# Attention over pairs of heads: where the values' products of the pair behind stand in TensorE's order

**Profile.** One profiled execution on the slowest core, in us unless ns is written; L12 is line 12 of the kernel. 1 busy time (PEld: TensorE's weight loads), 2 busy tenths in 40 slices (PEclk: granted clock), 3 DMA queues, 4 the chain that ended last, 5 costly groups with the idle time before them and its releaser, 6 DMA issues. The chain is left out here.

```text
span 3633.1 us, 54015 instructions
## 1 busy us (share of the span) xinstructions
PE 3359.9 (92%) x18718; PEld 2574.8 (71%) x18718; DVE 2545.8 (70%) x4107; ACT 2111.5 (58%) x3387; POOL 600.8 (17%) x304
## 2 busy tenths in 40 slices
PE   9999989699969999998799999899989996999996
PEld 5445668588758764877588888787648775888885
DVE  2996755799672366663898988622766638889896
ACT  2663651588732475552577877523755535778785
POOL 0012100132221002000133433110020001333341
PEclk9999999799989999999899999999999997999998
DMA  4000012777351101013899999511010128999996
GB/s 150 24 1 1 2 65 77 295 278 272 126 202 42 47 17 37 1 59 140 317 399 388 392 392 386 189 42 47 2 53 1 53 112 321 389 389 397 385 396 223
DMA packets 118514, 645.81 MB, mean 178 GB/s; under 512 B 17600, under 2 KB 20416, under 8 KB 66112
## 3 DMA queue, kind: packets, MB, share of 16 engines
q1 hardware_dynamic: 97888, 569.00, 40.0%
q0 software_dynamic: 15984, 58.20, 5.5%
q10 hardware_dynamic: 4464, 16.25, 1.1%
HBM read 581.02 MB, written 62.39 MB: 177 GB/s over the span
## 5 line engine op out<-in xcount | busy, mean ns | idle before, releaser
L3500 DVE TENSOR_TENSOR low_ring<-raw_ring,high_ring 128x2048 fp32r<-128x2048 f32 x384 | 861.4, 2285 | 63.9 <-ACT high_ring L3432 63.9
L3432 ACT ACTIVATE high_ring<-raw_ring 128x2048 fp32r<-128x2048 f32 x384 | 713.8, 1932 | 67.3 <-PEq L141 67.3
L3371 PE MATMUL ps<-high_ring,x_high 128*128 128x512 f32 x1024 | 405.4, 396 | 3.8 <-DVE x_low L3508 1.6
L3373 PE MATMUL ps<-high_ring,x_low 128*128 128x512 f32 x1024 | 399.2, 390 | 0.0
L3372 PE MATMUL ps<-low_ring,x_high 128*128 128x512 f32 x1024 | 398.9, 390 | 0.0
L3335 POOL DMA_INDIRECT residual<-out_e,add_to x32 | 292.7, 9148 | 264.3 <-ACT out_e L3463 226.8
L3371 PEld LDWEIGHTS ps<-high_ring,x_high 128*128 128x128 f32 x1024 | 192.2, 188 | 54.8 <-issue 13.9
L3373 PEld LDWEIGHTS ps<-high_ring,x_low 128*128 128x128 f32 x1024 | 192.2, 188 | 41.1
L3372 PEld LDWEIGHTS ps<-low_ring,x_high 128*128 128x128 f32 x1024 | 192.4, 188 | 38.1
L3371 PE MATMUL ps<-high_ring,h_high 128*128 128x512 f32 x512 | 202.7, 396 | 0.0
L3372 PE MATMUL ps<-low_ring,h_high 128*128 128x512 f32 x512 | 199.6, 390 | 0.0
(11 more groups left out here) (524 smaller groups left out, 7810.2 us busy)
## 6 DMA issues: line engine op xcount, KB each, us to landing
raw_ring<-in_expert_units SPq DMA_DIRECT2D x384, 1024.0 KB, 7.6
raw_experts<-in_expert_units SPq DMA_DIRECT2D x16, 3072.0 KB, 11.6
expert_out<-out ACTq DMA_DIRECT2D x31, 512.0 KB, 2.6
qk_body<-residual SPq DMA_DIRECT2D x16, 512.0 KB, 6.4
mix<-in_w_turned SPq DMA_DIRECT2D x16, 512.0 KB, 3.6
qk_tail<-in_w_out SPq DMA_DIRECT2D x8, 1024.0 KB, 7.8
mix<-residual SPq DMA_DIRECT2D x16, 512.0 KB, 3.3
residual<-mix SPq DMA_DIRECT2D x16, 512.0 KB, 2.6
```

What stands on the lines that cost most here:

```text
L3371: nc.tensor.matmul(ps[:, bank, :], left_high, high, start=first, stop=False)
L3373: return nc.tensor.matmul(ps[:, bank, :], left_low, high, start=False, stop=final)
L3432: nc.scalar.activation(w_high[:, n % RING, :], raw[n % UNITS], ACT.Copy).then_inc(high_ready, 1)
L3500: nc.vector.tensor_tensor(w_low[n % UNITS], raw[n % UNITS], w_high[:, n % RING, :].bitcast(F32), ALU.subtract).then_inc(low_ready, 1)
```

**Timings so far.**

| what | us |
|---|---|
| median of three runs | 3630.42 |
| profiled execution, its own time | 3634.87 |
| its span in the trace | 3633.1 |
| 440 to 470 us, sparse pairs of 5 and more chunks: TensorE busy / VectorE / ScalarE | 30.00 / 23.23 / 20.81 |
| 470 to 490 us, mostly seven-chunk pairs | 20.00 / 14.21 / 13.41 |
| 490 to 520 us, the last pairs | 26.41 / 15.17 / 14.93 |
| 1290 to 1330 us, neighbourhood pairs, first layer | 40.00 / 32.67 / 29.83 |

**Computes.**

```python
# first block, queries of 128 (chosen keys in the kernel: a mask over all keys up to the query's block)
logits = jnp.einsum('bthd,btkd->bthk', qb, k_sel).astype(jnp.float32) * (dh ** -0.5)
logits = jnp.where(valid[:, :, None, :], logits, -jnp.inf)
p = jax.nn.softmax(logits, -1).astype(v.dtype)
return jnp.einsum('bthk,btkd->bthd', p, v_sel)
...
# second block, per row of the grid
s = jnp.einsum('bchd,brcjhd->bhcrj', q_row, k_win).astype(jnp.float32) * scale
s = s + bias[None].astype(jnp.float32)
p = jax.nn.softmax(s.reshape(B, NA_HEADS, GRID_W, wh * ww), axis=-1)
return jnp.einsum('bhcrj,brcjhd->bchd', p, v_win)
```

**Modification.** TensorE's order alone is changed. The values of the pair behind come directly behind the scores, ahead of the remaining groups of probabilities. The instructions, their sizes and all waits stay as they are.

```diff
@@ -381,9 +381,9 @@
                 turn_probs(p, range(min(2, groups[p])))
                 if p + 3 < N:
                     score(p + 3)
-                turn_probs(p, range(2, groups[p]))
                 if p >= 1:
                     values(p - 1)
+                turn_probs(p, range(2, groups[p]))
             back(N - 3)
             back(N - 2)
             values(N - 1)
```

**Estimate beforehand.** TensorE was taken to bound the loop in pairs with more than two groups. Terms +5.4, +0.8, about 0 and about -1 us summed to +5.2 us (0.14%): 3635.5 us, range 3629 to 3641.

**After the run.** Run time stayed within half a per cent, up by 0.33%.

The kernel takes 3645.15 us (median of nine runs) against 3632.43 us before, timed in the same rounds: ratio 1.0033, 95% interval 1.0024 to 1.0041, that is 9 to 15 us more. The predicted range, 3629 to 3641 us, doesn't hold it.

The account below looks back on a forecast made before the run.

Parts of the forecast that it names:

- no wait to remove: Seven-chunk pairs: TensorE runs from one back turn over scores, remaining turns and values without a gap, about 5.55 us a pair.
- the circle and its size: Pairs with four groups: remaining turns to VectorE's freed buffer 4.2 us, half the scores 1.0, values 1.7: 6.9 us, 1.35 more.
- how many pairs pay: The longer pair time can happen behind the four seven-chunk pairs, which still have scores after them: +5.4 us.
- the last pairs: Last pairs, without scores: values fill waits of TensorE, about -1 us.
- the banks: Six-chunk pairs may lose 0.1 us each at a bank, +0.8 us; five-chunk pairs, third group copied by ScalarE, about 0.
- The slower course that it named: Bank waits cost 0.3 us in all 24 three-group pairs, +7 us more, 3643 us; slower by over 0.2% had chance 0.32.

**Why the prediction was wrong.**

**The main cause.** The change takes the values' 1.75 us out from between a pair's remaining turns (its third and fourth group of probabilities) and the next pair's work on TensorE. In pairs of seven and eight chunks VectorE copies the last of those turned groups, and its write (the scaling of a finished pair into the output) and its reductions (mask and maxima) for coming pairs stand behind that copy. Before, TensorE worked through values meanwhile. Now it waits: 1.01 us ahead of the back turn and 0.36 in the scores, and a seven-chunk pair takes 6.97 us instead of 5.53. With that one copy moved to ScalarE, and the change kept, the pair takes 6.03 us, and of the 10.66 us that the sparse stage lost from its fifteenth back turn to its last, 7.10 come back.

**Right: no wait to remove.** The prediction said that TensorE ran without a gap through these pairs, so that an earlier product gains nothing there. No kind of pair with remaining turns got faster: a five-chunk pair of the sparse call takes 0.06 us more, a seven-chunk pair 1.44.

**Right: the circle and its size.** It said that the turns, the copy, the write, the reductions, the second half of the scores and the values would take 6.9 us together before the next pair's remaining turns could start, 1.35 us more than a pair took: a circle, in which each step waits for the one before and the next pair's first step for this pair's last. Measured were 6.97 us for a seven-chunk pair and, over the five intervals between back turns that pay for it, 7.18 / 5 = 1.44 us more on average. That it is the circle and not one wait is shown by two runs. With the back turn put behind the scores its wait of 1.01 us vanished, but TensorE waited 0.56 us ahead of the next pair's turns and 0.50 us ahead of the scores instead, at 7.23 us a pair. With the write taken out of the circle the pair took 6.57 us, the sum of the remaining steps.

**Wrong: how many pairs pay.** The prediction counted four intervals, +5.4 us. There are five: the first seven-chunk pair already waits at its end, 1.01 us for the write behind its own fourth group, and the first eight-chunk pair still has scores in its turn of the loop. That is 7.18 us.

**Wrong: the last pairs, the largest miss.** The prediction took about 1 us off for the last pairs, which have no scores left beside them, because values would fill TensorE's waits; it gave no row for that. They cost 2.42 us more. The step that failed was to look for a circle only where scores follow. Another runs through the write alone: ScalarE's next exponential waits for it, the copy of a pair's result stands behind that exponential, and the values need that copy, 5.79 us a pair where two of the three took 4.54 and 4.53 before. With the write put ahead of the copies, the last five intervals between back turns fell from 20.49 to 18.40 us (18.07 before). With the change in the last three pairs alone, their three intervals took 16.61 us instead of 14.62.

**Undersized: the banks.** TensorE turns the probabilities in two PSUM banks, and waits for the copy out of a bank before it uses that bank again. For this the prediction had 0.1 us for each six-chunk pair, 0.8 us in all, and nothing for five-chunk pairs. There are four six-chunk pairs, so by its own price it should have added 0.4 us. Pairs with three groups cost 1.06 us in the sparse stage, about 0.27 for a six-chunk pair, and 0.99 us in the two layers together (4.09 us instead of 4.03 for a five-chunk neighbourhood pair). Behind the six-chunk pairs of the changed kernel the trace names ScalarE's copy of a turned group as what the next turn waited for, 0.23 us:

```profile
469.33 0.63 PE L351 MATMUL ps<-ident,probs 128*128 128x128 f32 x4 [0.23 <-ACT turned L424]
```

For five-chunk pairs it names no such wait, though the eight turns behind the back turn take 1.25 us instead of 1.04; that their 0.06 us is a bank's too isn't shown. For pairs with four groups the wait is 0.45 us once the fourth group's copy is ScalarE's; that a third bank would remove it was not tried.

**The slower course that it named.** The prediction's rival was a bank wait of 0.3 us in all 24 pairs with three groups, 7 us more, 3643 us. That lies close to the measured 3645.15 us by chance: these pairs cost 1.06 + 0.99 = 2.05 us in all.

**The sum.** 7.18 + 1.06 + 0.99 + 2.42 = 11.65 us, against the forecast 5.2; measured were 12.7 us, 9 to 15 by the interval. Of the 6.45 us that the forecast lacked, the last pairs are 3.42, the fifth interval and the longer circle 1.78, the pairs with three groups 1.25.

In TensorE's fixed order one late operand holds up work that is ready. The Trainium skill, in "PSUM — Partial Sum Buffer", section "Engine vs sequencer instructions", says that matmuls start and complete in program order. The trace agrees: in a seven-chunk pair of the changed kernel the copies that free both banks had ended by 494.60 + 0.42 = 495.02 us, yet the turns that stand behind the back turn began only at 495.71, after the back turn's wait for the write had ended at 495.57.

**What to carry to other kernels.**

Work that stands on an engine between a product and the next instruction that needs what another engine makes of it hides that other engine's time. Before moving it, follow every operation that the other engine has queued behind it, here a write, reductions and, one engine further, an exponential and a copy. Add up each closed circle, with and without the optional stages, and compare it with the pair's present time. If one wait is moved and the time stays, the circle is the limit: take a link out of it or shorten one, as the moved copy did here (6.97 to 6.03 us a pair).

**Not expected of the hardware.**

With the change in the last three pairs alone, the last 32 values ran at a granted clock of 0.54, about the lower of TensorE's two levels (1.2 and 2.4 GHz), after 2 us (510 to 512) in which TensorE was busy for 0.51 us; they took 3.63 us, against 1.97 at full clock. The changed kernel has the same order and the same waits of 1.27 and 0.55 us there, and its last values ran at a granted clock of 1.00. Its rows:

```profile
520.01 0.30 PE L374 MATMUL ps<-ident,pair_out 128*128 128x128 f32 x1 [1.27 <-DVE heads_out L490]
520.85 0.30 PE L374 MATMUL ps<-ident,pair_out 128*128 128x128 f32 x1 [0.55 <-DVE heads_out L490]
521.18 1.97 PE L364 MATMUL ps<-turned,small 128*64 128x128 f32 x32
```

Why the clock fell in one and not in the other, the runs don't show; the first is a single execution.
